# A two-layer decoder with a top-2 mixture of experts: router with a running count, first refill in two transfers, two ring slots handed over sooner

## The chip, the cores and the metric

One core of a Trainium2 chip runs the whole network in one launch. The metric is device time in microseconds, the median of several executions; smaller is better. One further execution was taken with the profiler; all rows below come from it.

## The reference

The input is 256 tokens of width 1024, in float32. Layer 0 mixes tokens with a gated linear recurrence, layer 1 with differential attention; each mixer is followed by a mixture of experts, and the sum goes on to the next layer. The experts of a layer are what matters here:

```python
coarse = softmax(t @ wg + bg)                   # 4 groups, top 1
fine = (t @ we + be).reshape(T, 4, 8)           # 8 experts in the chosen group, top 2
gates = one_hot(top 2) * weights                # 32 columns, two of them not zero
for wgu, wd, g in experts:                      # all 32 experts
    a, u = split(t @ wgu, 2)
    acc += g * ((silu(a) * u) @ wd)
```

With equal scores the first maximum is taken. All weights are float32: an expert has 1024 x 1024 for its first products and 512 x 1024 for its second.

## The kernel before

**Stages.** The order is mixer A, experts of layer 0, mixer B, experts of layer 1, final norm. In the mixers, each float32 weight is split into a rounded high part (ScalarE casts it, `split_high`) and a low rest (VectorE subtracts, `split_low`), and TensorE makes three passes over the parts. Work is written out by hand in program order on every engine, with semaphores between them.

**The ring.** Weights come in units of 2 MB, each issued by SyncE on one queue, into a ring of nine slots. An expert has three units: (e, 0) and (e, 1) are the two halves of its first weights, (e, 2) its second. Unit (e, i) has slot 3(e mod 3) + i. Eleven units are loaded ahead of an expert layer: those of experts 0, 1 and 2 and two of expert 5, where (2, 1) and (2, 2) go to two spare places that other tiles give up late. `first_waits` says for what SyncE waits ahead of each of them; the waits stand in one order, so a unit whose slot is free still waits behind those ahead of it in the list. Slots 3 to 6 also serve the mixers: as buffers for high parts (slots 5 and 6 in A, 3 and 4 in B) and, in A, as scratch for the recurrence (`KF`, `EX`, `OSQ_A`, `OX_A` in slot 6).

**Refills.** After the eleven units, SyncE waits for expert 0's first half of the first products (`up_half`), for the second (`up_done`) and for the second product (`down_done`), and issues unit (3, 0), (3, 1), (3, 2) into the freed slots; from there on a loop does the same for each expert.

**Experts.** An expert has 32 places for tokens. TensorE gathers the tokens with a 0/1 table (`gather`, 16 products on line 821) that VectorE builds from the router's result (`build_dispatch`, line 1708); ScalarE copies the rows (line 1316); TensorE turns them (`turn_rows`, line 828); VectorE multiplies by the gain into `XE` (line 1726); `up` makes the first products (line 839): 32 on the four row blocks of unit (e, 0), then 32 on unit (e, 1); then come silu, product, `down` (line 859) and `combine` (line 871).

**Router.** `first_max` finds the first maximum in ten rows of eight scores, twice: maximum, equality with it, 8 x 10 numbers of (position - 100 x equal), their minimum, equality with the minimum. Each operation waits for the one ahead of it (`own.link`). Then the counts on TensorE (lines 890 to 894) give each token its place.

**Mixer A's end.** For four pairs of heads, `states` leaves the states in PSUM, ScalarE squares them into `OSQ_A` (line 1230), VectorE sums (line 1571), GpSimd makes the reciprocal roots, and VectorE scales and gates into `OX_A` (line 1581), which TensorE turns. Meanwhile TensorE works through the last halves of the weights (`rows_half`, line 644), which wait for `split_low`.

## Time and profile before

| | us |
|---|---|
| median of 3 runs (lowest, highest) | 1155.48 (1155.19, 1156.84) |
| profiled execution: time | 1155.75 |
| profiled execution: span, first to last instruction | 1153.7 |
| busy in the span: TensorE | 889.9 (77%) |
| busy: VectorE | 288.8 (25%) |
| busy: ScalarE | 232.3 (20%) |
| busy: GpSimd | 74.4 (6%) |
| moved by transfers | 444.14 MB, mean 385 GB/s |

The times of the rows are microseconds from the start of the span. PE is TensorE, DVE VectorE, ACT ScalarE, POOL GpSimd, SPq the queue of SyncE. "L839" is line 839 of the kernel before; a row with x32 stands for 32 instructions that follow each other. Ends of matrix products are modelled, so a product's busy time can be a little long.

### The profile page before, as it was taken

How to read it: one execution, taken by the hardware profiler on the slowest of the kernel's cores; microseconds unless marked ns; L12 is line 12 of the kernel's file. 1: busy time of each engine (PE TensorE's matmuls, PEld its weight loads, DVE VectorE, ACT ScalarE, POOL GpSimd, SP SyncE). 2: the span in 40 equal slices, each digit the busy share in tenths (PEclk: the TensorE clock that was granted, in tenths of full speed). 3: DMA queues.
4: the chain of work that ended last, by engine and by line, in shares of the span. 5: the costliest groups of instructions: out<-in, count | busy, mean ns of one | idle time of the engine just before them, and what ended most of it. 6: DMA issues, size and time to landing. Idle time of an engine off the chain costs nothing.

```text
span 1153.7 us, 23269 instructions
## 1 busy us (share of the span) xinstructions
PE 889.9 (77%) x10160; PEld 544.1 (47%) x10160; DVE 288.8 (25%) x626; ACT 232.3 (20%) x435; POOL 74.4 (6%) x139
## 2 busy tenths in 40 slices
PE   7999989866666676667679998997666677666764
PEld 7988855433333333333369886553333333333332
DVE  4765532101101011111166854111111101011011
ACT  4864331100000000000065642110000000000001
POOL 1111000000000000000010021000000000000000
PEclk9999999989989889988989999998989978899799
DMA  9853999999999999999995469999999999999996
GB/s 358 269 230 115 401 346 427 426 428 429 428 428 428 429 428 428 428 429 428 427 389 205 149 267 421 405 425 429 429 429 428 429 428 427 429 428 427 429 430 285
DMA packets 50925, 444.14 MB, mean 385 GB/s; under 512 B 8842, under 2 KB 9028, under 8 KB 26052
## 3 DMA queue, kind: packets, MB, share of 16 engines
q1 hardware_dynamic: 50768, 443.51, 92.6%
q8 instruction: 32, 0.52, 0.2%
q14 instruction: 9, 0.07, 0.0%
q10 hardware_dynamic: 116, 0.03, 0.0%
HBM read 442.48 MB, written 1.05 MB: 384 GB/s over the span
## 4 chain that ended last, share of the span: by engine, by line
DMA 62%; PE 33%; DVE 2%; issue 1%; ACT 1%; POOL 0%; SPq 0%; POOLq 0%; DVEq 0%
DMA ring<-in_expert_w_gu_dram 55%; PE PS L644 17%; PE PS L839 7%; DMA ring<-in_expert_w_down_dram 7%; PE PS L859 2%; PE PS L871 1%; PE PS L821 1%; PE PS L623 1%; PE PS L609 1%; PE PS L692 0%; PE PS L828 0%; PE PS L694 0%; DMA H<-in_x_dram 0%; PE PS L1009 0%; PE PS L696 0%
## 5 line engine op out<-in xcount | busy, mean ns | idle before, releaser
L839 PE MATMUL PS<-ring,WK 128*32 128x256 f32 x4032 | 295.2, 445 | 226.4 <-DMA ring<-in_expert_w_gu_dram 225.2
L839 PEld LDWEIGHTS PS<-ring,WK 128*32 128x32 f32 x4032 | 143.1, 124 | 365.3 <-DMA ring<-in_expert_w_gu_dram 184.4
L1715 DVE TENSOR_TENSOR WK<-WK,PS 128x128 f32<-128x128 f32 x64 | 18.4, 288 | 680.9 <-ACT WK L1320 680.9
L859 PE MATMUL PS<-ring,WK 128*32 128x256 f32 x1984 | 119.4, 380 | 4.7 <-DMA ring<-in_expert_w_down_dram 3.0
L1320 ACT ACTIVATE WK<-PS 128x128 f32<-128x128 f32 x64 | 17.8, 278 | 491.8 <-PE PS L839 491.7
L871 PE MATMUL PS<-WK 32*128 32x256 f32 x1024 | 96.5, 448 | 6.7 <-ACT WK L1324 1.0
L519 POOL TENSOR_TENSOR WK<-WK 128x256 f32<-128x256 f32 x64 | 39.3, 617 | 765.2 <-DVE WK L1708 745.7
L859 PEld LDWEIGHTS PS<-ring,WK 128*32 128x32 f32 x1984 | 63.2, 111 | 50.3 <-DMA ring<-in_expert_w_down_dram 11.0
L644 PE MATMUL PS<-WK_rounded,ring_rounded 128*128 128x256 f32 x304 | 73.1, 284 | 0.0
L821 PE MATMUL PS<-XN,WK 128*32 128x256 f32 x1024 | 71.1, 396 | 2.5 <-issue 1.7
L1506 DVE TENSOR_TENSOR ring_rounded<-ring,ring_rounded 128x2048 fp32r<-128x2048 f32 x27 | 61.8, 2293 | 38.1 <-ACT ring_rounded L1191 38.0
L644 PE MATMUL PS<-XT_rounded,ring_rounded 128*128 128x256 f32 x352 | 64.6, 286 | 1.0 <-DVE ring_rounded L1506 0.7
L871 PEld LDWEIGHTS PS<-WK 32*128 32x128 f32 x1024 | 42.6, 195 | 48.1 <-PE PS L871 32.9
L644 PE MATMUL PS<-ring_rounded,XT_rounded 128*128 128x512 f32 x192 | 64.0, 399 | 0.0
L1316 ACT COPY WK<-PS 128x256 f32<-128x256 f32 x64 | 23.8, 373 | 199.0 <-PE PS L821 199.0
L644 PE MATMUL PS<-ring_rounded,WK_rounded 128*128 128x512 f32 x160 | 62.5, 391 | 0.0
L1191 ACT CAST ring_rounded<-ring 128x2048 fp32r<-128x2048 f32 x27 | 51.6, 1918 | 35.4 <-PE PS L644 35.1
L644 PEld LDWEIGHTS PS<-XT_rounded,ring_rounded 128*128 128x128 f32 x352 | 55.2, 193 | 2.2 <-DVE ring_rounded L1506 1.1
L644 PEld LDWEIGHTS PS<-WK_rounded,ring_rounded 128*128 128x128 f32 x304 | 53.9, 193 | 0.0
L1324 ACT COPY WK<-PS 128x256 f32<-128x256 f32 x64 | 23.8, 373 | 98.4 <-PE PS L859 98.4
L1722 DVE COPY WK<-PS 128x256 f32<-128x256 f32 x64 | 27.0, 423 | 51.0 <-PE PS L849 51.0
L644 PEld LDWEIGHTS PS<-ring_rounded,XT_rounded 128*128 128x128 f32 x192 | 36.1, 188 | 7.8 <-issue 0.7
(256 smaller groups left out, 783.7 us busy)
## 6 DMA issues: line engine op xcount, KB each, us to landing
ring<-in_expert_w_gu_dram SPq DMA_DIRECT2D x126, 2048.0 KB, 40.6
ring<-in_expert_w_down_dram SPq DMA_DIRECT2D x60, 2048.0 KB, 40.3
ring<-in_a_w_in_dram SPq DMA_DIRECT2D x7, 2048.0 KB, 18.6
ring<-in_w_kv_dram SPq DMA_DIRECT2D x4, 2048.0 KB, 21.0
ring<-in_a_w_out_dram SPq DMA_DIRECT2D x2, 2048.0 KB, 13.9
spare<-in_expert_w_gu_dram SPq DMA_DIRECT2D x2, 2048.0 KB, 16.3
spare<-in_expert_w_down_dram SPq DMA_DIRECT2D x2, 2048.0 KB, 8.6
ring<-in_expert_w_down_dram SPq DMA_DIRECT2D x4, 1024.0 KB, 39.0
```

Source lines behind the costliest of these rows:

```text
L519: gp.tensor_tensor(GD[:, buf].rearrange("p t (q c) -> p t q c", q=LANES), PD[:, buf].unsqueeze(2).to_broadcast([P, TB, LANES, CAP]), gate[ ...
L644: op = mm(out, lhs[a], rhs[b], start=first and i == 0, stop=final and i == 2)
L821: last = mm(PS[CAP * q:CAP * (q + 1), B_XG, 0:YL], pd[:, t], XN[:, t, q * YL:(q + 1) * YL], start=(t == 0), stop=(t == TB - 1), tile_posit ...
L839: last = mm(PS[CAP * q:CAP * (q + 1), B_GU, 0:2 * FL].rearrange("p (a f) -> p a f", a=2), xe[:, k % 2, k // 2, :], cw[:, :, q, :], start=( ...
L859: last = mm(PS[CAP * q:CAP * (q + 1), B_Y, 0:YL], HG[:, c * CAP:(c + 1) * CAP], w[:, c, q * YL:(q + 1) * YL], start=(c == 0), stop=(c == L ...
L871: last = mm(PS[:, 2 * t + q // 2, (q % 2) * YL:(q % 2 + 1) * YL], GT[CAP * q:CAP * (q + 1), t * P:(t + 1) * P], YS[CAP * q:CAP * (q + 1), ...
L1191: nc.scalar.copy(high_of(n), half_of(ring, n)).then_inc(w_high, 1)
L1316: nc.scalar.copy(LR, PS[:, B_XG, 0:YL]).then_inc(ss.rows_taken, 1)
L1324: nc.scalar.copy(YS, PS[:, B_Y, 0:YL]).then_inc(ss.y_taken, 1)
L1506: vt(half_of(ring_r, n), half_of(ring, n), high_of(n).bitcast(F32), ALU.subtract).then_inc(w_low, 1)
L1715: vt(HH, HS, PS[:, B_GU, FL:2 * FL], ALU.mult).then_inc(ss.multiplied, 1)
L1722: nc.vector.tensor_copy(GT, PS[:, B_TR, 0:2 * P]).then_inc(ss.turned_taken, 1)
```

## The change

The kernel has seven edits:

1. `first_max` counts equals along each row with a running sum (a scan that `row_keep` sets back at each row's start) and takes the entry where the count is 1 and the score equals the maximum: four linked operations in place of five.
2. `build_dispatch` makes the table of expert 0 by itself and then those of experts 1 and 2; before, it made all three in one instruction.
3. `keep_clocked(n)` puts n small bf16 products, whose result nobody reads, into three pauses of TensorE ahead of expert 0's products: 10, 6 and 8.
4. The first refill (3, 0) is issued in two transfers of 1 MB. The first waits for `first_part`, which TensorE raises behind the second of the four row blocks; the other for `up_half`. TensorE waits for the first transfer (`refill_landed`) ahead of expert 3.
5. In layer 0 unit (2, 0) is second in the list and waits for `extras_ready`, the last reader of slot 6; before, it waited for the last turn of the states.
6. For that, `OSQ_A` goes and `OX_A` moves into the columns of `XN` that hold the values. ScalarE squares the states in four accumulating activations a pair, which leave the sums directly; VectorE's sums go. `states_gated` of the first two pairs waits for the last `states`.
7. In layer 1 unit (1, 0) is third in the list and waits for half 10 of the mixer, where before it was fourth and waited for half 12.

```diff
+        row_keep = sb("row_keep", [P, TB * GROWS * E8])
...
-        OSQ_A = ring[:, 6, 2048:3072].rearrange("p (b c) -> p b c", b=2)
-        OX_A = ring[:, 6, 3072:4096].rearrange("p (b c) -> p b c", b=2)
+        OX_A = [XN[:, :, 512 + 256 * i:768 + 256 * i].rearrange("p b (j v) -> p b j v", j=2) for i in range(2)]
...
                 freed = (ss.up_half, ss.up_done, ss.down_done)
-                for i in range(3):
+                s = unit_slot(l, 0, 0)
+                for part, given_up, arrived in ((0, (first_part, l + 1), refill_landed), (1, (freed[0], 1), landed[s])):
+                    c = slice(2048 * part, 2048 * (part + 1))
+                    sp.wait_ge(*given_up)
+                    sp.dma_start(ring[:, s, c], gu_v[l][:, 3, 0, c]).then_inc(arrived, 16)
+                for i in range(1, 3):
...
-            expert_layer(0, FIRST_UNITS,
+            expert_layer(0, FIRST_UNITS[:1] + FIRST_UNITS[6:7] + FIRST_UNITS[1:6] + FIRST_UNITS[7:],
...
-                          (1, 1): [(proj, 16)], (2, 0): [(ax_psum, 4)], (5, 1): [(first_heads, 1)], (2, 1): [(first_heads, 1)],
+                          (1, 1): [(proj, 16)], (2, 0): [(extras_ready, 2)], (5, 1): [(first_heads, 1)], (2, 1): [(first_heads, 1)],
...
-            expert_layer(1, FIRST_UNITS[:5] + FIRST_UNITS[6:9] + FIRST_UNITS[5:6] + FIRST_UNITS[9:],
-                         {(0, 0): [(half_done, 8)], (0, 1): [(half_done, 10)], (0, 2): [(half_done, 12)], (1, 0): [(half_done, 12)],
+            expert_layer(1, FIRST_UNITS[:2] + FIRST_UNITS[3:4] + FIRST_UNITS[2:3] + FIRST_UNITS[4:5] + FIRST_UNITS[6:9] + FIRST_UNITS[5:6] + FIRST_UNITS[9:],
+                         {(0, 0): [(half_done, 8)], (0, 1): [(half_done, 10)], (0, 2): [(half_done, 12)], (1, 0): [(half_done, 10)], (1, 1): [(half_done, 12)],
...
+            own.link(gp.memset(row_keep[:], 1.0))
+            gp.memset(row_keep[:].rearrange("p (r j) -> p r j", j=E8)[:, :, 0:1], 0.0).then_inc(consts_ready, 1)
...
+            def keep_clocked(n):
+                for _ in range(n):
+                    mm(PS[:, B_Y, 0:P], ones[:], before[:], start=True, stop=True)
...
+                        if k == 1 and part:
+                            last.then_inc(part, 1)
...
                 last.then_inc(ranks_psum, 1)
+                keep_clocked(10)
                 pe.wait_ge(rows_scaled, TB * (l + 1))
...
+                    if refilled:
+                        pe.wait_ge(refill_landed, 16 * (l + 1))
...
                 fetch(0, 0)
+                keep_clocked(6)
                 turn_rows(ss, 1)
-                begin(0, 0, 0, between=lambda: fetch(1, 1))
+                keep_clocked(8)
+                begin(0, 0, 0, between=lambda: fetch(1, 1), part=first_part)
...
             def square_states(p):
                 act.wait_ge(a_psum, p + 1)
-                if p >= 2:
-                    act.wait_ge(a_sums, p - 1)
-                af(OSQ_A[:, p % 2, :], PS[:, 4 + p, :], ACT.Square).then_inc(a_sq, 1)
+                if p:
+                    act.wait_ge(a_sums, p)
+                for i in range(4):
+                    op = af(UNUSED, PS[:, 4 + p, i * P:(i + 1) * P], ACT.Square, accum_out=hsum[:, 4 * p + i:4 * p + i + 1])
+                    if i < 3:
+                        own.link(op)
+                op.then_inc(a_sums, 1)
...
-            def states_summed(p):
-                dve.wait_ge(a_sq, p + 1)
-                red(hsum[:, 4 * p:4 * p + 4], OSQ_A[:, p % 2, :].rearrange("p (i v) -> p i v", i=4), AX, ALU.add).then_inc(a_sums, 1)
-
             def states_gated(p):
...
+                else:
+                    dve.wait_ge(a_psum, 4)
...
                     own.link(vt(tried, src, wide_(top), ALU.is_equal))
-                    own.link(stt(out=tried, in0=tried, scalar=-100.0,
-                                 in1=slot_iota[:, 0:E8].unsqueeze(1).to_broadcast([P, TB * GROWS, E8]), op0=ALU.mult, op1=ALU.add))
-                    own.link(red(first_at.rearrange("p r j -> p (r j)"), tried, AX, ALU.min))
-                    own.link(vt(hot, tried, wide_(first_at), ALU.is_equal))
+                    own.link(nc.vector.tensor_tensor_scan(seen.rearrange("p r j -> p (r j)"), row_keep[:], tried.rearrange("p r j -> p (r j)"),
+                                                          0.0, ALU.mult, ALU.add))
+                    own.link(stt(out=hot, in0=seen, scalar=1.0, in1=tried, op0=ALU.is_equal, op1=ALU.mult))
...
-                build_dispatch(es, 0, 0, GRP)
+                build_dispatch(es, 0, 0, 1)
+                build_dispatch(es, 1, 1, GRP - 1)
```

## Rows read from the trace of the kernel before

**Rows 1.** The page's part 4: shares of the chain that ended last, by engine.

```profile
DMA 62%; PE 33%; DVE 2%; issue 1%; ACT 1%; POOL 0%; SPq 0%; POOLq 0%; DVEq 0%
```

**Rows 2.** Stretches of time: engines' busy time (instructions), granted clock, DMA share, GB/s.

```profile
154.50:157.50 3.00, 1.52 (x21) 0.67 (x20) 2.53 (x15) 0.31 (x2) 0.00 (x0) 1.00 0.63 131
...
161.50:165.50 4.00, 4.00 (x68) 2.18 (x60) 0.06 (x1) 1.93 (x3) 0.81 (x2) 0.97 0.56 145
...
200.00:560.00 360.00, 248.07 (x3361) 122.07 (x3357) 38.89 (x125) 26.31 (x77) 15.41 (x25) 0.91 1.01 428
...
721.50:725.00 3.50, 3.50 (x60) 1.86 (x52) 0.12 (x1) 1.93 (x3) 0.00 (x0) 1.00 0.77 234
```

**Rows 3.** SyncE's issues in order of time: start, us, line, transfer.

```profile
154.98 0.33 SPq L409 DMA_DIRECT2D spare<-in_expert_w_down_dram  x1
162.52 2.92 SPq L406 DMA_DIRECT2D ring<-in_expert_w_gu_dram  x2
...
659.93 0.34 SPq L406 DMA_DIRECT2D ring<-in_expert_w_gu_dram  x1
675.81 0.33 SPq L406 DMA_DIRECT2D ring<-in_expert_w_down_dram  x1
...
714.24 0.33 SPq L409 DMA_DIRECT2D spare<-in_expert_w_down_dram  x1
721.96 2.92 SPq L406 DMA_DIRECT2D ring<-in_expert_w_gu_dram  x2
```

**Rows 4.** Pieces of the chain of work that ended last: start, us, what.

```profile
108.07 10.90 PE PS L644 x48
...
155.79 0.84 issue
...
157.76 0.38 ACT WK L1316
...
158.90 0.44 DVE WK L1726
159.38 3.07 PE PS L839 x32
...
163.31 1.73 PE PS L839 x32
...
718.47 3.42 PE PS L839 x32
```

**Rows 5.** Two lines' instructions: durations in ns (least, median, most), first and last start.

```profile
L753 PE MATMUL PS<-before,ones x10: 219/219/219, 9.8 to 10.3; 128*128 128x128 bf16 x10
...
L1524 DVE TENSOR_TENSOR_SCAN ring<-WK,ring x4: 1193/1214/1659, 42.2 to 67.0; 128x512 f32<-128x512 f32 x4
```

**Rows 6.** VectorE in order of time: start, us, line, operation, [idle before].

```profile
83.33 1.29 DVE L1557 TENSOR_TENSOR ring<-WK,far_decay 128x512 f32<-128x512 f32 x2
...
112.79 2.29 DVE L1506 TENSOR_TENSOR ring_rounded<-ring,ring_rounded 128x2048 fp32r<-128x2048 f32 x1 [2.42 <-ACT ring_rounded L1191]
...
151.95 0.24 DVE L1676 TENSOR_REDUCE WK<-WK 128x10 f32<-128x80 f32 x1
...
153.32 0.24 DVE L1691 SCALAR_TENSOR_TENSOR WK<-WK 128x80 f32<-128x80 f32 x1
...
156.18 0.36 DVE L1708 TENSOR_TENSOR WK<-WK,slot_iota 128x192 f32<-128x192 f32 x1
```

**Rows 7.** ScalarE in order of time, mixer A.

```profile
92.73 1.91 ACT L1191 CAST ring_rounded<-ring 128x2048 fp32r<-128x2048 f32 x1 [7.51 <-PE PS L644]
...
106.37 0.59 ACT L1230 ACTIVATE ring<-PS 128x512 f32<-128x512 f32 x1
```

**Rows 8.** ScalarE's groups by form, mixer B: count, busy us, mean ns, idle before.

```profile
L1374 ACT ACTIVATE ring<-ring,att_s 128x128 f32<-128x128 f32 x16 | 6.4, 397 | 7.5 <-DVE att_s L1811 7.5
L1374 ACT ACTIVATION_READ_ACCUMULATOR ring<-ring,att_s 128x1 f32 x32 | 6.1, 189 | 0.0
```

**Rows 9.** GpSimd in order of time, the first 30 us.

```profile
5.87 0.19 POOL L508 TENSOR_SCALAR ssum<-ssum 128x1 f32<-128x1 f32 x1 [2.33 <-ACT XN L1147]
```

More of the change, by code:

```diff
@@ L127, in trunk @@
         EX = ring[:, 6, 2048:4096]
-        OSQ_A = ring[:, 6, 2048:3072].rearrange("p (b c) -> p b c", b=2)
-        OX_A = ring[:, 6, 3072:4096].rearrange("p (b c) -> p b c", b=2)
+        OX_A = [XN[:, :, 512 + 256 * i:768 + 256 * i].rearrange("p b (j v) -> p b j v", j=2) for i in range(2)]
+        UNUSED = att_s[:, :, :].rearrange("p a b -> p (a b)")
         BC = ring[:, 3, 0:2048]
@@ L169, in trunk @@
         logit, tried, hot1, hot2, rest = (rows_at(1472 + 80 * i) for i in range(5))
-        top1, top2, first_at = (rows_at(1872 + 10 * i, w=1) for i in range(3))
+        top1, top2 = (rows_at(1872 + 10 * i, w=1) for i in range(2))
+        seen = rows_at(832)
         small = WK4[:, 1902:1982].rearrange("p (i t g) -> p i t g", i=10, t=TB)
@@ L190, in trunk @@
         landed = [sem(f"landed{i}") for i in range(NS)]
+        first_part, refill_landed = sem("first_part"), sem("refill_landed")
         spare_landed = [sem(f"spare_landed{i}") for i in range(2)]
@@ L215, in trunk @@
         sc_zero, score_psum, sc_dve = sem("sc_zero"), sem("score_psum"), sem("sc_dve")
-        a_psum, a_sq, a_sums, a_rstd = sem("a_psum"), sem("a_sq"), sem("a_sums"), sem("a_rstd")
+        a_psum, a_sums, a_rstd = sem("a_psum"), sem("a_sums"), sem("a_rstd")
         ax_ready, ax_psum, at_high, at_low = sem("ax_ready"), sem("ax_psum"), sem("at_high"), sem("at_low")
@@ L715, in turn_states @@
                 for i in range(4):
-                    last = tr(PS[:, TURN_A[p], i * P:(i + 1) * P], OX_A[:, p % 2, i * P:(i + 1) * P], ident[:])
+                    last = tr(PS[:, TURN_A[p], i * P:(i + 1) * P], OX_A[p % 2][:, i // 2, i % 2, :], ident[:])
                 last.then_inc(ax_psum, 1)
@@ L829, in turn_rows, with up @@
                 last.then_inc(ss.rows_turned, 1)
-            def up(ss, xe, wa, wb, wait_a, wait_b, count, between=None):
+            def up(ss, xe, wa, wb, wait_a, wait_b, count, between=None, part=None):
                 pe.wait_ge(ss.gather_taken, count)
@@ L908, in spare_home, with begin, step @@
                     return spare[i - 1][:, :].rearrange("p (k n) -> p k n", k=4), (spare_landed[i - 1], 16 * (l + 1))
-                def begin(j, e, third, second=None, between=None):
+                def begin(j, e, third, second=None, between=None, part=None):
                     wa, wait_a = home(j, 0, third)
                     wb, wait_b = second or home(j, 1, third)
-                    up(ss, XE[j], wa, wb, wait_a, wait_b, e + 1, between)
-                def step(j, e, third, last=False, next2=True, before_last=False, third_unit=None, next_second=None):
+                    up(ss, XE[j], wa, wb, wait_a, wait_b, e + 1, between, part)
+                def step(j, e, third, last=False, next2=True, before_last=False, refilled=False, third_unit=None, next_second=None):
                     turn(es, ss, GD[:, j], e + 1)
@@ L942, in expert_layer @@
                 step(1, 1, 0, next_second=spare_home(1))
-                step(2, 2, 0, third_unit=spare_home(2))
+                step(2, 2, 0, third_unit=spare_home(2), refilled=True)
                 with pe.Fori(0, 9) as it:
@@ L1580, in states_gated @@
                         i, h = 2 * b + j, 2 * p + j
-                        op = stt(out=OX_A[:, p % 2, i * P:(i + 1) * P], in0=PS[:, 4 + p, i * P:(i + 1) * P],
+                        op = stt(out=OX_A[p % 2][:, b, j, :], in0=PS[:, 4 + p, i * P:(i + 1) * P],
                                  scalar=hrstd[:, 4 * p + i:4 * p + i + 1], in1=GATE[:, b, h * P:(h + 1) * P],
@@ L1620, in _ @@
             split_low(11)
-            states_summed(0)
             dve.wait_ge(router_landed, 16 * 10)
@@ L1630, in _ @@
             split_low(12)
-            states_summed(1)
             score_near(6)
@@ L1635, in _ @@
             wa_split_low(0)
-            states_summed(2)
-            states_summed(3)
             split_low(14)
@@ L1677, in first_max @@
                     own.link(vt(tried, src, wide_(top), ALU.is_equal))
-                    own.link(stt(out=tried, in0=tried, scalar=-100.0,
-                                 in1=slot_iota[:, 0:E8].unsqueeze(1).to_broadcast([P, TB * GROWS, E8]), op0=ALU.mult, op1=ALU.add))
-                    own.link(red(first_at.rearrange("p r j -> p (r j)"), tried, AX, ALU.min))
-                    own.link(vt(hot, tried, wide_(first_at), ALU.is_equal))
+                    own.link(nc.vector.tensor_tensor_scan(seen.rearrange("p r j -> p (r j)"), row_keep[:], tried.rearrange("p r j -> p (r j)"),
+                                                          0.0, ALU.mult, ALU.add))
+                    own.link(stt(out=hot, in0=seen, scalar=1.0, in1=tried, op0=ALU.is_equal, op1=ALU.mult))
                 dve.wait_ge(block_rstd, TB * (l + 1))
                 dve.wait_ge(logits_psum, l + 1)
+                if l == 0:
+                    dve.wait_ge(consts_ready, 6)
                 flat = logit.rearrange("p r j -> p (r j)")
@@ L1755, in expert_layer, with step @@
                 times_up(1)
-                def step(j, e, last=False, next2=True, before_last=False, next3=True):
+                def step(j, e, last=False, next2=True, next3=True):
                     take_turned(e + 1)
```

## The prediction

> **What bounds the kernel now.** I read the chain of work that ended last first [rows 1]: 62% of it is transfers and 33% TensorE, so the kernel has two kinds of stretch. The reader should then look at the stretches of time with the rate of the transfers [rows 2]. From 200 to 560 us, in the middle of layer 0's experts, 428 GB/s are moved without a break; a unit of 2.097 MB takes 4.9 us at that rate. There TensorE waits for weights, and its clock, or the work between experts, costs nothing. What counts in an expert layer is only how long the stream stands still between its first unit and its last: the last unit's landing starts the next stage, and a pause of the stream is a pause of the whole kernel. Ahead of each expert layer the dense mixer is bound by TensorE, with the stream waiting for slots; pauses there are free so long as the eleven units that are loaded ahead of the first expert are in place in time.
>
> So I looked for pauses that are not free: those behind the last unit loaded ahead, (2,2), until the first refill, (3,0), is at full rate. In layer 0 they lie from 161.5 to 165.5 (145 GB/s), in layer 1 from 721.5 to 725.0 (234 GB/s) [rows 2]. Worked out as lost stream time: 4.0 x (1 - 145/428) = 2.64 us and 3.5 x (1 - 234/428) = 1.59 us.
>
> The queue of issues [rows 3] says why. (3,0) is issued at 162.52 and 721.96, 0.07 us behind the end of the first half of expert 0's first products (159.38 + 3.07 and 718.47 + 3.42 [rows 4]), and a transfer that comes to an empty queue needs time to start: (2,2) was issued at 154.98, and from 154.5 to 157.5 only 131 GB/s x 3 us = 393 KB were moved [rows 2], 0.92 us at full rate, so of the 2.52 us behind the issue at least 1.6 were lost. With a little of the unit ahead of it in those 393 KB I take 1.7. Check: 154.98 + 1.7 + 4.9 = 161.6, where the stall begins.
>
> **The change, part by part.** *First refill in two.* Its first megabyte waits for the first two of the four row blocks of the first half, not for all four. At full clock a half takes 1.73 us (the row at 163.31 in [rows 4]), so the signal comes 0.87 us after its start.
>
> *Small products in pauses.* The same 32 products took 3.07 and 3.42 us at the start of expert 0 and 1.73 us right after [rows 4]: the granted clock had dropped to its lower level after TensorE had stood in short pauses behind the router. The fillers are ten, six and eight bf16 products; the trace has ten of this shape, started within 0.6 us [rows 5]. Ten end about 0.6 us after the counts, inside the 0.84 us pause ahead of the gather; six and eight take some 0.35 and 0.45 us in two pauses in which ScalarE copies (0.38 us) and VectorE multiplies (0.44) [rows 4]. I cost them at nothing; without that cover they would put off the refill by 0.1 to 0.5 us. I expect them to hold the clock, which is at its upper level right before and right after, where TensorE works without such pauses; if not, see the rivals.
>
> *Router.* A search for the first maximum takes 153.32 - 151.95 = 1.37 us for five linked operations, 0.27 each [rows 6]. The new one has four, one of them a scan. The trace's scan has 512 elements and takes 1.21 us [rows 5]; 80 elements cost at least the 0.24 us of their neighbours and at most 1.21 x 80/512 + 0.24 = 0.43. I take 0.33: 1.18 us a search, 0.19 less, 0.38 for two (bounds 0.2 to 0.55). The first dispatch table, built for one expert and not for three (0.36 us [rows 6]), comes some 0.15 us sooner; the other two follow behind it and are not needed until later. Together the products of expert 0 start 0.5 us sooner: 158.85 and 717.94.
>
> *The refill's new time.* 158.85 + 0.87 + 0.07 = 159.8 in layer 0 and 718.9 in layer 1, 2.7 and 3.1 us sooner. What the end gets of it is capped by the stream: (2,2) is still flowing.
>
> *Layer 0.* (2,2) waits for the stream's copy into PSUM on TensorE, which no edit moves, and comes to an empty queue. So it ends at 161.6 as before, 1.8 us behind the refill's issue. The start of 1.7 us is then hidden and the whole 2.64 us are won, and not more. Handing slot (2,0) over sooner, behind the extras (83.33 + 1.29 = 84.6 [rows 6]), moves 4.9 us of transfer into an idle stretch, but the queue is empty again at 154.98 with or without it: worth nothing here.
>
> *Layer 1.* There the queue is full: nine units lie in front of the refill from 675.81 on [rows 3], and 675.81 + 1.7 + 9 x 4.9 = 721.6, where the stall begins [rows 2]. Unit (1,0), sent right behind (0,1) at 659.93, leaves eight. Seven of them ahead of (2,2) take 1.7 + 34.3 us, to 711.8, or 713.5 if the queue runs dry once; both are before (2,2)'s issue at 714.24. So (2,2) ends at 714.24 + 1.7 + 4.9 = 720.8, with the refill issued 1.9 us before. The stream gains 721.5 - 720.8 = 0.7 and the 1.59 us behind: 2.25, and up to 0.3 more, as the old (2,2) ran a little past 721.5. I take 2.4. This hand-over pays.
>
> *Stage A.* Squares of the states move their sums from VectorE to four accumulating activations. The first two sets of four have cover: ScalarE waits 7.5 us for TensorE behind the first and stands idle behind the second too. The last two are tight. They begin at 106.37; two casts of 1.9 us [rows 7] and a VectorE subtraction of 2.3 us [rows 6] follow before TensorE's last weight half, whose products start at 108.07 + 10.90 x 36/48 = 116.25 [rows 4]. With a step p for each activation the half is ready at 106.37 + 8p + 3.8 + 2.3 = 112.5 + 8p, which is late from p = 0.47 us on. The nearest row, an accumulating activation of 128 elements, takes 0.40 us and its read-out, partly behind it, 0.19 [rows 8]; the link adds a wait. Between 0.45 (no stall) and 0.59 (0.9 us) I take 0.48: a stall of 0.1 us. The sums on VectorE that go away had no one waiting on the path. GpSimd's two fills at the start fit in the 2.33 us that it waits there [rows 9].
>
> *Sum.* 2.64 + 2.4 - 0.1 = 4.9 us. The profiled execution has a span of 1153.7 and a time of 1155.75, so 2.05 around it; 1153.7 - 4.9 + 2.05 = 1150.85. The median of the runs is 0.27 under the profiled one: **1150.6 us**, 0.42% faster.
>
> **A rule weighed.** Rows 2 show no start between transfers that are already queued: 360 us at 428 GB/s hold 73 units. The Trainium skill ("DMA: Bandwidth & Descriptors", section "Anatomy of one DMA — SWDGE (gpsimd) path") gives a transfer a fixed cost of about 2.0 us beside its bytes, fitted on another issuing path; read as paid for each transfer, splitting one would cost 2.0 us a layer and the sum would be 0.9 us. The steady stretch speaks against that reading, and it is the second rival below with a price from the rows.
>
> **Rivals.** 1. *The clock drops all the same.* A half then takes about 3.45 us, the signal comes at 1.73, the issues are at 160.65 and 719.7, and the leads over (2,2)'s end are 0.95 and 1.1 us; of the start of 1.7 us, 0.75 and 0.6 are paid. Gain 4.9 - 1.35 = 3.55: 1151.9. For it: the drop came although the pauses that the chain shows there are each under a microsecond [rows 4]. Against: most of that time is now filled.
> 2. *The second half pays a start of its own.* 1.7 us in each layer: gain 1.5, 1154.0, which is no measurable change.
> 3. *The early hand-over in layer 1 fails* because something else still fills the queue up to 721.5: gain 2.5, 1153.0.
> 4. *Slower: stage A.* The linked accumulating activations are far dearer than the nearest row. The place is the last weight half at 116.25; the stall is 8p - 3.8 us and goes straight into the end, since stage A is bound by TensorE and the refills of both layers come later by it. From p = 1.1 us it eats the gain, from 1.4 the kernel is slower by over 0.2%; at 1.5 the time is about 1158.8. Against it: the row of 0.40 us [rows 8].
>
> **How the numbers follow.** Forecast 0.62, first rival 0.18, second 0.10, third 0.05, fourth 0.05. 0.2% is 2.3 us, about what a measurement of this kernel can tell from no change. Forecast, rivals 1 and 3 lie beyond it: faster 0.85; rival 2 is the same: 0.10; rival 4 slower: 0.05. Range: at the low end the runs' own spread (1155.19 to 1156.84 before) and a stall of zero, 1149.2; at the high end rival 3 with a little of rival 1, 1153.3.
>
> **What would show it.** Right: the issues of (3,0) near 159.8 and 718.9, in two transfers; the rate at 420 GB/s or more from 158 to 168 and from 717 to 728; granted clock 1 in expert 0's first products and about 1.8 us for 32 of them; layer 0's last landing some 2.5 us sooner, the end some 4.9. Wrong: a dip between the two halves (rival 2), products of 3.4 us there (rival 1), a wait of TensorE on VectorE's subtraction near 116 (rival 4), (2,2) of layer 1 still ending at 721.8 (rival 3). A stream that stays whole with the end unmoved would refute the first paragraph.

## The result and the profile after

Beside each other on the same chip the changed kernel takes 1153.97 us (median of 20 runs) and the kernel before 1156.55 (20 runs): ratio 0.9978, 95% interval 0.9972 to 0.9985. That is 2.6 us faster, where 4.9 were forecast. The profiled execution has a span of 1151.3 us (before 1153.7).

The stretches of [rows 2] in the changed kernel, with two more around the refills and, as the last two rows, the ones for which the prediction named a rate (last column GB/s):

```profile
154.50:157.50 3.00, 2.85 (x43) 2.00 (x44) 1.75 (x12) 0.68 (x3) 0.00 (x0) 1.00 0.68 186
160.00:163.00 3.00, 3.00 (x52) 1.71 (x44) 0.05 (x1) 1.93 (x3) 0.94 (x2) 1.00 0.93 363
161.50:165.50 4.00, 3.61 (x62) 2.29 (x58) 1.34 (x4) 1.71 (x3) 0.00 (x0) 1.00 0.97 395
200.00:560.00 360.00, 241.96 (x3328) 119.74 (x3320) 38.87 (x125) 25.75 (x76) 15.37 (x25) 0.92 1.01 428
720.00:723.00 3.00, 2.61 (x44) 1.49 (x40) 0.91 (x3) 1.92 (x3) 0.04 (x1) 1.00 0.91 281
721.50:725.00 3.50, 3.11 (x53) 2.18 (x53) 1.35 (x4) 0.81 (x3) 0.00 (x0) 1.00 0.98 403
158.00:168.00 10.00, 9.59 (x168) 6.25 (x172) 2.31 (x10) 2.68 (x5) 1.76 (x3) 1.00 1.02 420
717.00:728.00 11.00, 10.49 (x184) 6.88 (x188) 2.42 (x11) 2.68 (x5) 1.76 (x3) 1.00 0.99 390
```

Where 145 and 234 GB/s stood before, there are 395 and 403: both pauses of the stream are mostly gone. The 420 GB/s that the prediction asked for are reached in layer 0 and not in layer 1 (390, with 281 from 720 to 723). SyncE's queue, to set against [rows 3]:

```profile
154.38 0.33 SPq L412 DMA_DIRECT2D spare<-in_expert_w_down_dram  x1
159.15 1.19 SPq L428 DMA_DIRECT2D ring<-in_expert_w_gu_dram  x2
713.45 0.33 SPq L412 DMA_DIRECT2D spare<-in_expert_w_down_dram  x1
718.25 1.19 SPq L428 DMA_DIRECT2D ring<-in_expert_w_gu_dram  x2
```

The refill is issued 3.4 and 3.7 us sooner by the clock of the trace, 2.8 and 2.9 when counted from the layer's first issue (the whole of this profiled execution runs 0.6 us ahead from its first instructions on, which no edit explains). TensorE between the counts and expert 0, to set against [rows 4]:

```profile
154.65 0.72 PE L625 MATMUL PS<-before,ones 128*128 128x128 bf16 x10
155.44 1.07 PE L835 MATMUL PS<-XN,WK 128*32 128x256 f32 x16
156.44 0.51 PE L625 MATMUL PS<-before,ones 128*128 128x128 bf16 x6
157.27 0.61 PE L625 MATMUL PS<-before,ones 128*128 128x128 bf16 x8
158.02 1.93 PE L853 MATMUL PS<-ring,WK 128*32 128x256 f32 x32
160.63 1.91 PE L853 MATMUL PS<-ring,WK 128*32 128x256 f32 x32
```

The first 32 products of expert 0 take 1.93 us, not 3.07, and the gather comes right behind the ten small products. This part is as forecast. The largest single loss stands 430 us further on, where layer 0 ends. TensorE at this layer switch, first in the kernel before, then in the changed one: the last expert's combining products (x16), the transposes of the normed stream, the first product of mixer B.

```profile
584.34 1.52 PE L871 MATMUL PS<-WK 32*128 32x256 f32 x16 [0.49 <-ACT WK L1324]
589.22 1.54 PE L609 MATMUL PS<-ident,XN 128*128 128x128 f32 x6 [3.36 <-DVE XN L1473]
591.43 2.29 PE L609 MATMUL PS<-ident,XN 128*128 128x128 f32 x10 [0.68 <-issue]
593.99 0.77 PE L644 MATMUL PS<-XT_rounded,ring_rounded 128*128 128x256 f32 x2 [0.26 <-DVE WK_rounded L1485]
```

```profile
582.33 1.52 PE L887 MATMUL PS<-WK 32*128 32x256 f32 x16 [0.49 <-ACT WK L1349]
589.45 3.68 PE L619 MATMUL PS<-ident,XN 128*128 128x128 f32 x16 [5.61 <-issue]
593.39 0.77 PE L658 MATMUL PS<-XT_rounded,ring_rounded 128*128 128x256 f32 x2 [0.26 <-DVE WK_rounded L1510]
```

The transposes' input is there at 587.15 in the changed kernel:

```profile
586.40 0.75 DVE L1498 TENSOR_SCALAR XN<-H,rstd 128x1024 f32<-128x1024 f32 x1
```

Yet TensorE starts only at 589.45, and its idle time is put down to "issue": nothing that the profile shows held it. Before, six transposes ran on time and ten stood behind an "issue" pause. From the start of the combining products to mixer B it is 593.99 - 584.34 = 9.65 us before and 593.39 - 582.33 = 11.06 after: 1.41 us given back.

The difference of the two spans, by stretches:

| stretch | before | after | difference |
|---|---|---|---|
| start to the issue of (0,0) of layer 0 | 77.33 | 76.72 | -0.61 |
| to the landing of unit (7,0) of layer 0 | 143.01 | 141.01 | -2.00 |
| to the last combining products | 364.00 | 364.60 | +0.60 |
| to the first product of mixer B (the switch) | 9.65 | 11.06 | +1.41 |
| to the issue of (0,0) of layer 1 | 51.33 | 51.16 | -0.17 |
| to the landing of (7,0) of layer 1 | 134.98 | 133.13 | -1.85 |
| to the last combining products | 363.86 | 364.13 | +0.27 |
| to the end | 9.54 | 9.49 | -0.05 |

Unit (7,0) is the one whose landing TensorE waits for some 55 us behind the refill; from there on units land 4.90 us apart, so what the refill won is settled there. The -0.61 of the first row is not the change's: in the twelve other traces of kernels with all or most of the change, layer 0 starts at 77.3 to 78.1 us. The +0.60 is a single landing, half of the layer's last unit, which comes 0.63 us late (at 578.22); in layer 1 a unit comes 0.35 us late (at 1135.26).

### The profile page after: what moved, and what is told of

It is laid out like the page before. It is cut to its first block, busy times and chain, and to the rows that moved or that the text cites. A ratio compares the mean times of both kernels' runs of the same rounds, so it can differ in the third digit from the quotient of the medians.

```text
span 1151.3 us, 23390 instructions
## 1 busy us (share of the span) xinstructions
PE 885.3 (77%) x10208; PEld 544.8 (47%) x10208; DVE 286.1 (25%) x620; ACT 235.5 (20%) x463; POOL 75.8 (7%) x141
## 4 chain that ended last, share of the span: by engine, by line
DMA 62%; PE 33%; DVE 2%; issue 1%; ACT 1%; POOL 0%; SPq 0%; POOLq 0%; DVEq 0%
DMA ring<-in_expert_w_gu_dram 54%; PE PS L658 17%; DMA ring<-in_expert_w_down_dram 7%; PE PS L853 7%; PE PS L875 2%; PE PS L887 1%; PE PS L835 1%; PE PS L637 1%; PE PS L619 0%; PE PS L706 0%; PE PS L842 0%; PE PS L708 0%; DMA H<-in_x_dram 0%; PE PS L1030 0%; PE PS L710 0%
## 5 line engine op out<-in xcount | busy, mean ns | idle before, releaser
L887 PE MATMUL PS<-WK 32*128 32x256 f32 x1024 | 93.4, 434 | 6.7 <-ACT WK L1349 1.0
L835 PE MATMUL PS<-XN,WK 128*32 128x256 f32 x1024 | 68.5, 385 | 0.9 <-DVE WK L1746 0.8
```

The costliest lines, as they stand in the source:

```text
L835: last = mm(PS[CAP * q:CAP * (q + 1), B_XG, 0:YL], pd[:, t], XN[:, t, q * YL:(q + 1) * YL], start=(t == 0), stop=(t == TB - 1), tile_posit ...
L887: last = mm(PS[:, 2 * t + q // 2, (q % 2) * YL:(q % 2 + 1) * YL], GT[CAP * q:CAP * (q + 1), t * P:(t + 1) * P], YS[CAP * q:CAP * (q + 1), ...
```

## The experiments

The theory after the result: **code loading**. TensorE's program is loaded in blocks while it runs (the trace of the changed kernel has 33 such loads of 16 KB each, the last at 1144 us). A branch skips the extra expert rounds at the end of layer 0; what follows it is loaded ahead up to a fixed place in the program. The 24 small products are 48 instructions (a weight load and a product each), so the transposes behind the branch slid beyond that place. The rivals: the late transposes come from the refill or another engine; and, for the rest of the shortfall, the start of a transfer that comes to a nearly empty queue, or a start of its own for the second part.

All results in one table: ratio to the kernel before run beside it, with its 95% interval; the transposes that ran ahead of the "issue" pause; then, from each profile, the switch and the stretch from the issue of (0,0) to the landing of (7,0) in both layers, in us.

| kernel | ratio (interval) | ahead | switch | layer 0 | layer 1 |
|---|---|---|---|---|---|
| before | 1 | 6 | 9.65 | 143.01 | 134.98 |
| changed | 0.9978 (0.9972, 0.9985) | 0 | 11.06 | 141.01 | 133.13 |
| without small products | 0.9972 (0.9963, 0.9981) | 6 | 9.64 | 141.04 | 134.88 |
| before + small products | 0.9998 (0.9989, 1.0007) | 0 | 11.07 | 142.43 | 135.77 |
| all wide | 0.9952 (0.9939, 0.9966) | 16 | 8.97 | 141.02 | 132.85 |
| all wide, again | 0.9962 (0.9949, 0.9976) | 16 | 8.97 | 141.43 | 133.80 |
| wide in the pauses only | 0.9981 (0.9972, 0.9989) | 0 | 11.01 | 141.84 | 133.08 |
| before, wide | 0.9992 (0.9983, 1.0) | 16 | 8.97 | 142.10 | 134.44 |
| one refill | 0.9976 (0.9966, 0.9986) | 0 | 11.05 | 141.33 | 134.70 |
| all wide, one refill | 0.9964 (0.9952, 0.9976) | 16 | 8.98 | 141.31 | 132.55 |
| all wide, four parts | 0.9979 (0.9970, 0.9987) | 16 | 8.98 | 143.00 | 135.01 |
| late (1,0) in layer 1 | 0.9982 (0.9973, 0.9991) | 0 | 10.34 | 141.46 | 133.65 |
| all wide, late (2,0) in layer 0 | 0.9962 (0.9949, 0.9976) | 16 | 8.98 | 140.80 | 132.49 |
| all wide, no products in pauses | 0.9965 (0.9951, 0.9978) | 16 | 8.98 | 140.88 | 134.86 |
| all wide, late (2,1) in layer 0 | one run | 16 | 8.98 | 145.64 | 133.45 |
| all wide, unrolled | 1.0013 (1.0003, 1.0023) | 16 | 8.97 | 141.06 | 132.56 |

### The layer switch

**Without small products.** The three calls are taken out of the changed kernel:

```diff
-                keep_clocked(10)
...
-                keep_clocked(6)
...
-                keep_clocked(8)
```

> The changed kernel without its 24 small products a layer. Theory of code loading: TensorE's program is loaded in blocks, the 48 instructions of the small products push the code that follows the skipped extra-rounds branch into a block that is not loaded when layer 0 ends, and TensorE stands until it has come. Without them the place is that of the kernel before: from the last landing of layer 0 to the first product of mixer B 11.2 us instead of 12.6, with six of the sixteen transposes ahead of the pause. In exchange the granted clock falls in the router and the first 32 expert products take 3.1 to 3.4 us again, which puts the refill's two parts 0.7 and 1.3 us later in each layer. Time: as the changed kernel within 0.5 us (-2 to -3 us against before). Rival, that the late transposes have to do with the refill or with another engine: the switch stays at 12.6 us and the time is 1.4 us or so above the changed kernel (-1.2 against before).

Six transposes ran ahead again and the switch is 9.64 us (the expectations count it from the last landing, 1.6 us sooner). So the small products are what lengthened it.

**Before + small products.** The kernel before with `keep_clocked` and those three calls.

> The kernel before with the 24 small products a layer and nothing else of the change. Code loading: the layer switch gets longer, from 11.2 to 12.6 us, no transpose ahead of the pause, though the refill, the router and the hand-overs are as before; the first expert products take 1.75 us instead of 3.07, so that the refill starts 1.3 us sooner in each layer. Time: -2.6 + 1.4 = -1.2 us against before. Rival: the switch stays at 11.2 us, time -2.6 us.

No transpose runs ahead, the switch is 11.07 us, though refill, router and hand-overs are those of before: the rival of another cause is out. Layer 0 gained only 0.58 us and layer 1 lost 0.79, not the 1.3 gained that was expected, though the refill is issued 1.3 and 1.5 us sooner; the time shows no change. Why the earlier issue won so little here is not shown.

**All wide.** Each row of small products becomes two products of 512 columns. The code is 64 instructions shorter than the changed kernel's:

```diff
+            before4 = before[:].unsqueeze(1).to_broadcast([P, 4, P])
...
-            for _ in range(10):
-                mm(PS[:, 2, 0:P], ones[:], before[:], start=True, stop=True, skip_group_check=True)
+            for _ in range(2):
+                mm(PS[:, 2, :], ones[:], before4, start=True, stop=True, skip_group_check=True)
...
-                    mm(PS[:, B_Y, 0:P], ones[:], before[:], start=True, stop=True)
+                    mm(PS[:, B_Y, :], ones[:], before4, start=True, stop=True)
...
-                keep_clocked(10)
+                keep_clocked(2)
```

and the same for 6, 8 and the 8 between the last two experts.

> The changed kernel with every row of small products written as two products of 512 columns (2 for 10, 6 and 8 in the router, 2 for 8 between the last experts, 2 for 10 at the start): 64 instructions fewer ahead of the layer switch. Code loading: at least ten of the sixteen transposes stand in the block that is already loaded, they run as soon as their input is there, and the switch takes 10.6 us instead of 12.6; time 2.0 us below the changed kernel, -4.6 us against before. Rival, that the place of the code has nothing to do with it: switch 12.6 us, time as the changed kernel (-2.6). If the wide products don't hold the granted clock, the first expert products take over 3 us and 2 to 3 us are lost again.

```profile
582.92 1.52 PE L888 MATMUL PS<-WK 32*128 32x256 f32 x16 [0.49 <-ACT WK L1350]
587.80 3.68 PE L620 MATMUL PS<-ident,XN 128*128 128x128 f32 x16 [3.37 <-DVE XN L1499]
591.89 0.77 PE L659 MATMUL PS<-XT_rounded,ring_rounded 128*128 128x256 f32 x2 [0.41 <-DVE WK_rounded L1511]
```

All sixteen transposes start as soon as VectorE has written their input; the "issue" pause is gone, the switch 8.97 us, 2.09 shorter than in the changed kernel. The kernel is 5.5 us faster than before.

**Wide in the pauses only** (the opening row and the one between the last experts stay small) is the control: same wide form, but 12 instructions more than the kernel before.

> The changed kernel with the 24 small products a layer written as six of 512 columns, the rest as it is: 36 instructions fewer than the changed kernel, 12 more than the kernel before. Code loading: in the kernel before, the loaded block ended behind the sixth transpose, that is 12 instructions into them; 12 more ahead of the place leave none or one of them inside, so the transposes stand as in the changed kernel, the switch from the combining products to mixer B takes 11.1 us (before 9.65, all wide 8.97), and the time is that of the changed kernel, -2.6 us against before. Rival, that the wide form as such and not the place of the code gained the last version its 5.5 us: all of it or most of it is seen here too, -5 us.

```profile
582.97 1.52 PE L888 MATMUL PS<-WK 32*128 32x256 f32 x16 [0.49 <-ACT WK L1350]
590.15 3.57 PE L620 MATMUL PS<-ident,XN 128*128 128x128 f32 x16 [5.67 <-issue]
593.98 0.77 PE L659 MATMUL PS<-XT_rounded,ring_rounded 128*128 128x256 f32 x2 [0.26 <-DVE WK_rounded L1511]
```

The pause is back, 11.01 us. The wide form by itself gains nothing.

**Before, wide:** only the opening row and the one between the last experts, in the kernel before.

> The kernel before with nothing but the two rows of small products that it already has (10 at the start, 8 between the last experts) written as two of 512 columns each: 28 instructions fewer ahead of the switch. Code loading: all sixteen transposes run ahead of the load, the switch takes 9.0 us instead of 9.65, and the time is 0.7 us below before. Rival, that wide products gain elsewhere: more than 1.5 us.

The switch is 8.97 us as expected, the median 1.1 us below before. So, counted in instructions against the kernel before: 28 and 16 fewer let all sixteen run ahead, 0 six, 12 and 48 more none. Twelve instructions are just the six transposes. That is what a fixed place in the program predicts; the wide form does not explain it, as it stands in kernels with the pause and without.

The loads themselves say the same. In all seven traces with the pause, TensorE goes on 2.4 to 2.7 us after a load of a block has begun: in the changed kernel at 586.85 and 589.45, in the kernel before at 588.99 and 591.43. In late (1,0), further down, that load begins 0.8 us sooner behind the combining products than in the changed kernel, and the switch is 0.7 us shorter, with the same program on TensorE. With 16 instructions fewer only fourteen transposes lie ahead of the place, but the load, begun at 587.56, is in before the fifteenth is due at 590.85.

**All wide, again,** beside the relatives below:

> The all-wide version once more, beside three relatives. If the gain of 5.5 us is the change's 2.6 and the 2.1 us by which the switch is shorter, the time is -4.7 us against before, the switch 8.97 us again. Rival: a good part of the 5.5 us belonged to that one set of runs, -4 us or less.

4.4 us faster this time, a little under the 4.7 expected: about 5 us together, of which the switch is 2.1 against the changed kernel.

### The refill

**One refill.** The changed kernel with unit (3,0) as one transfer of 2 MB behind `up_half`.

```diff
-                for part, given_up, arrived in ((0, (first_part, l + 1), refill_landed), (1, (freed[0], 1), landed[s])):
...
-                for i in range(1, 3):
+                for i in range(3):
```

> The changed kernel with the first refill as one transfer of 2 MB, issued when the first half of expert 0's products is done. Theory of the start-up: what the stream still loses at the refill is the time from the issue to the first bytes, so that an issue 0.85 us later (159.15 to 160.0) costs 0.85 us in each layer: 1.7 us above the changed kernel, -0.9 against before. Rival of the prediction (the second half pays a start of its own): the split is worth nothing, time as the changed kernel (-2.6).

The issue comes 0.87 us later, and the time is that of the changed kernel. The same edit on the all-wide version:

> The all-wide version with the first refill as one transfer of 2 MB, issued behind the first half of expert 0's products. Theory of the start-up: 0.87 us later in each layer, 1.7 us above the all-wide version; from the traces of the two versions with small products, from the first issue to the first wait for weights, 0.3 us in layer 0 and 1.6 in layer 1. Rival (the second part pays a start of its own): no slower than the all-wide version.

No slower either (0.9964 against 0.9962). The split is worth nothing that these runs can show. But the rival's reason, a start paid by the second part, is not what the traces have: in the changed kernel the first megabyte has landed at 165.56 and the second at 168.04, 2.48 us behind, which is 1 MB at the steady rate (2.45).

**All wide, four parts,** each behind one row block:

```diff
+                for k, arrived in enumerate((refill_landed, refill_landed, refill_landed, landed[s])):
+                    c = slice(1024 * k, 1024 * (k + 1))
+                    sp.wait_ge(*((freed[0], 1) if k == 3 else (first_part, 3 * l + k + 1)))
```

> The version with every small product wide, and the first refill in four transfers of 0.5 MB, each behind one of the four row blocks. Theory of the start-up (what is lost at the refill is the time from its first issue to the first bytes): the first issue comes 0.24 us sooner, up to 0.5 us gained over both layers, -6 us against before. Rival (each part pays a start of its own, or more issues cost the queue more than they gain): slower than the all-wide version (-5.5) by 1 us or more.

The first issue does come 0.45 us sooner, and each layer is 2 us slower. The issues of the all-wide version and of this one, with KB of each and the median us from issue to landing:

```profile
ring<-in_expert_w_gu_dram SPq DMA_DIRECT2D x2, 1024.0 KB, 7.3
```

```profile
ring<-in_expert_w_gu_dram SPq DMA_DIRECT2D x4, 512.0 KB, 8.6
```

These times count the wait behind the parts ahead, so they are no price of a part. By the landings, the whole unit in layer 0 is there 8.66 us after (2,2), 3.75 more than its bytes take, against 1.2 in the all-wide version; in layer 1 the excess is 0.7, and 1.5 more follow on the next unit. The rows of a part are 4 KB instead of 8; whether that, the number of transfers or a block load is the cause was not tried.

**Late (1,0) in layer 1:** the second hand-over undone.

```diff
-(0, 2): [(half_done, 12)], (1, 0): [(half_done, 10)], (1, 1): [(half_done, 12)],
+(0, 2): [(half_done, 12)], (1, 0): [(half_done, 12)],
```

> The changed kernel with unit (1,0) of layer 1 sent as in the kernel before, behind half 12. By the forecast the queue of layer 1 then still flows until 721 and the issue of the refill comes while it flows: the hand-over is worth what was taken for it, 2.4 us, and the time is -0.2 us against before. Rival, that the hand-over moves the transfer into a stretch in which the stream would have caught up anyway: from the first issue of layer 1 to TensorE's first wait for weights 133.1 us as in the changed kernel and not 135, time -2.6 us.

The expectation mis-stated the forecast: of its 2.4 us only the 0.7 by which (2,2) ends sooner hang on the hand-over, the 1.59 of the stall on the refill's issue. Layer 1's stretch is 133.65 us, against 133.1 on average in seven traces with the hand-over (132.49 to 133.80). The difference of 0.6 us lies inside the spread of the seven, and the time cannot resolve it: what the hand-over is worth is not shown.

**All wide, late (2,0) in layer 0:** the first hand-over undone (`(2, 0): [(ax_psum, 4)]`, old order).

> The all-wide version with unit (2,0) of layer 0 handed over as in the kernel before. By the forecast worth nothing: time as the all-wide version within 0.5 us, and from the first issue of layer 0 to the first wait for weights 141.0 to 141.8 us, as with the early hand-over. Rival: the queue is then still busy with (2,0) when the refill is issued; that wait comes later by half a microsecond or more.

140.80 us, ratio unchanged: worth nothing, as forecast.

**All wide, no products in pauses:**

> The all-wide version without the products in the router's pauses: switch 8.97 us as in it (40 instructions or more of the block stay ahead). In layer 1 the granted clock falls as in the three runs without these products (3.3 to 3.6 us for the first 32), the second half of the refill is issued 0.9 us later and the first wait for weights comes 1.9 us later than in the all-wide version (134.9 for 133.0); in layer 0 the clock held in two of the three runs without them. Time 2 us above the all-wide version. Rival, that the clock is off the path since the refill was split: as the all-wide version.

In layer 1 the first 32 products take 3.52 us and (7,0) lands 1.1 to 2.4 us later than in its three relatives of the same set; the ratio moves by 0.0003, less than its interval, so that the 2 us of time that were expected are not shown. In layer 0 the clock held without them. Over all traces without these products, the 32 took 3.07, 1.93, 1.93 and 1.93 us in layer 0 and 3.42, 3.61, 3.27 and 3.52 in layer 1; with them, always 1.93.

### What is left of the stall

A unit is there when the last of the sixteen DMA engines has landed its part, and the trace has the sixteen landings of each transfer. In the steady stretch units follow each other by 4.90 us to within 0.02. Behind the refill of layer 0 they do not: from the end of (2,2) to the end of (3,0) it is 2.55 us more than the bytes take in the kernel before, 1.1 in the changed kernel (162.0, 165.6, 168.0), 1.0 in the all-wide and 1.5 in the changed kernel when these have one refill, though the issue leads the end of (2,2) by 2.87 us in the first of these three and by 2.0 and 2.35 in the others. Single landings behind it come 0.3 to 1.3 us late too, in different places in different traces. In these stretches, and not in the steady one, blocks of TensorE's program are loaded: in the changed kernel one at 161.2, then about every 8 us until 209.5, none from there to 574. Two more runs separate this from the start of a transfer.

**All wide, late (2,1):** the spare unit (2,1) of layer 0 goes last of the eleven.

```diff
-FIRST_UNITS[1:6] + FIRST_UNITS[7:],
+FIRST_UNITS[1:6] + FIRST_UNITS[7:8] + FIRST_UNITS[9:] + FIRST_UNITS[8:9],
```

> The all-wide version with the spare unit (2,1) of layer 0 issued last of the eleven, behind (2,2), so that some five microseconds of transfer are still queued when the first refill is issued; an idle stretch ahead of (5,2) gets longer instead, and the whole should be 3 to 5 us slower than the all-wide version. What is read is only the landing of the refill's first megabyte behind the transfer ahead of it, 2.45 us at the steady rate, 1.1 to 1.2 us more in eight traces with the split refill. Theory of the start-up (a transfer that comes to a queue that is about to run empty loses part of its start): with a longer queue ahead the excess is gone, 0 to 0.2 us. Theory of code loading (a block of TensorE's program is loaded through the same DMA engines at that moment and holds one of the sixteen up): the load still comes at that time and the excess, 0.5 us or more, shows in the transfer under way then.

```profile
155.33 0.33 SPq L412 DMA_DIRECT2D spare<-in_expert_w_down_dram  x1
155.71 0.43 SPq L412 DMA_DIRECT2D spare<-in_expert_w_gu_dram  x1
160.10 1.19 SPq L428 DMA_DIRECT2D ring<-in_expert_w_gu_dram  x2
```

(The expectation's 1.1 to 1.2 us are 1.1 to 1.6 in the eight traces.) (2,2) had landed at 163.20, (2,1) at 168.85, 0.75 us more than its bytes take although it had been queued for 7.5 us; a block was loaded at 163.9. The refill behind it landed with 0.03 us of excess. So in this trace the excess comes at that moment though another transfer is under way, and it is not the start of one. By the two numbers about 0.75 of the 1.1 us would be the load and some 0.4 the start; that is an estimate from one run. The span is 4.4 us longer than the all-wide version's, as expected.

**All wide, unrolled:** the same products with twelve experts written out.

```diff
-                with pe.Fori(0, 9) as it:
+                with pe.Fori(0, 5) as it:
...
+                for e in range(18, 30):
+                    step(e % GRP, e, e // GRP)
```

> The all-wide version in which TensorE's loop over experts 3 to 29 of each layer makes five rounds instead of nine and the twelve experts behind are written out, same products, same order. In the loop no block of TensorE's program is loaded and the units land 4.90 us apart in every trace. Theory that code loads hold up the stream: there will be loads from about 385 to 560 us and again in layer 1, and some of them put a landing 0.3 to 1.2 us late that the stream never wins back, so that the kernel gets 1 to 4 us slower. Rival, that the late landings behind the refill had another cause: 4.90 us apart there too, and the time as the all-wide version but for the layer switch, whose place in the code moves (0 to 2.1 us).

The edit changes TensorE's program alone, so the 26 loads that it adds are blocks of that program. The loads in the whole run, all wide and unrolled, and those of the unrolled one from 400 to 560 us, where the all-wide version has none:

```profile
q8 instruction: 32, 0.52, 0.2%
```

```profile
q8 instruction: 58, 0.95, 0.3%
...
q8 instruction: 10, 0.16, 0.4%
```

The landings that end TensorE's waits around 520 us, all wide, then unrolled:

```profile
517.64 3.19 PE L854 MATMUL PS<-ring,WK 128*32 128x256 f32 x32 [2.87 <-DMA ring<-in_expert_w_gu_dram]
527.42 1.93 PE L854 MATMUL PS<-ring,WK 128*32 128x256 f32 x32 [1.35 <-DMA ring<-in_expert_w_gu_dram]
```

```profile
518.47 3.24 PE L854 MATMUL PS<-ring,WK 128*32 128x256 f32 x32 [2.87 <-DMA ring<-in_expert_w_gu_dram]
529.64 1.93 PE L854 MATMUL PS<-ring,WK 128*32 128x256 f32 x32 [3.02 <-DMA ring<-in_expert_w_gu_dram]
```

Two units take 11.17 us here against 9.78, with a block loaded at 527.4. In layer 0 the late landings sum to 2.5 us, in layer 1 to 2.9, each in a unit in which a block was loaded, while other loads cost nothing. In the fifteen other traces, which have no loads in the steady stretches, none of some 140 units in each lands more than 4.92 us behind the one ahead. The kernel is 1.1 us slower than before by the medians (ratio 1.0013), some 6 us slower than the all-wide version: more than the 1 to 4 expected, in the direction that only the theory of code loading gives.

## Why the prediction was wrong, point by point

**The bound.** Right: the transfers bound the expert layers, and what was won at the refills was still there when TensorE left the layer, less the two late landings of 0.6 and 0.35 us.

**Router, clock, refill's time.** Right in the main. A search takes 1.18 us as taken, the counts come 0.38 us sooner after the layer's first issue, expert 0's products 0.75 sooner (0.5 taken); the clock holds. The refill is 2.76 us sooner in layer 0 (2.7 taken) and 2.94 in layer 1 (3.1). In layer 0, though, only one of four traces without the products shows the low clock. And no time shows a gain from the products: without them the ratio is 0.9972, against 0.9978, and in the all-wide version 0.9965, against 0.9962.

**The step that failed: "I cost them at nothing"**, of the small products, and with it the sum, which has no term for the layer switch. Their time was covered, as argued; their 48 instructions were not looked at as code. They cost 1.41 us of layer switch, 430 us further on, shown by taking them out, by putting them alone into the kernel before, and by shortening other code. In [rows 4] nothing pointed there; the pause of 0.68 us marked "issue" at 591.43 in the trace of before did.

**"The whole 2.64 us are won."** Mis-sized. In the changed kernel's trace layer 0 won 2.00 us, in nine traces with the refill issued at its new time 1.17 to 2.21, 1.84 on average. The issue led the end of (2,2) by 2.87 us, and still 1.1 us were lost at the refill: the stall was not all start-up. Part of it is most likely, by the two runs above, a block of TensorE's program in the same engines, which no earlier issue hides. The start itself was read too short: 1.7 us come from the rate, but by the last landing (2,2) ends 7.55 us behind its issue, 2.65 more than its bytes take, at 162.53 and not at 161.6. The base of these wins, 143.01, is one trace with the low clock; before, wide, with the same refill and the clock up, has 142.10. The times speak for the larger wins: the all-wide version is 4.4 to 5.5 us faster than before, of which 0.7 are its switch. The split itself, a quarter of the earlier issue, won nothing measurable.

**Layer 1, 2.4 us.** Mis-sized likewise: 1.85 in the changed kernel's trace, 1.18 to 2.49 in seven, 1.9 on average. The step on the queue failed: (5,2), the unit ahead of (2,2), was to be done before (2,2)'s issue and lands 2.9 us behind it (716.37, issue at 713.45). So (2,2) ends at 723.58 and not at 720.8, 79.0 us after the layer's first issue where the kernel before has 78.6; over the seven traces it is 77.1 to 79.0. The 0.7 that hung on the hand-over is not shown; what layer 1 won in the changed kernel's trace came behind (2,2). The hand-over of layer 0 is worth nothing, as forecast.

**Stage A, 0.1 us.** There is no wait on VectorE's subtraction; the four activations step by 0.40 us, below the 0.45 to 0.59 of the bounds.

**The sum.** 1.84 + 1.9 - 1.41 = 2.3 us, against 2.6 measured. Rivals 1 and 4 did not come about. Rival 2 names the very time (1154.0), which is luck: the kernel before took 1156.55 us beside it and not 1155.48, its gain of 1.5 us is too small, and the second part pays no start. Rival 3 comes nearest by the gain, 2.5 us, and its sign is there, (2,2) of layer 1 ending no sooner; but by it layer 1 would have won nothing, so its number is luck too.

**The rule weighed.** The Trainium skill ("DMA: Bandwidth & Descriptors", section "Anatomy of one DMA — SWDGE (gpsimd) path"), read as 2.0 us for each transfer, would by an estimate make four parts 6 us a layer dearer than one; the all-wide versions show 1.7 and 2.5 us, and nothing for two parts.

**A rule for the switch.** The Trainium skill ("Runtime: NRT & Kernel Launch", section "Instruction fetch mechanics") says that a program is loaded ahead in sequence in blocks of 256 instructions and that a taken branch to a place not yet loaded waits for its block; the traces agree: in the changed kernel TensorE starts 2.3 us behind its input and 2.6 us behind the start of the load. The same section of the Trainium skill calls the crossing of a block mostly hidden. On TensorE it is, in the unrolled version, where it waits for transfers alone from 400 to 560 us; for a stream that is the bound it is not, 5.4 us over both layers there, and the measurement decides.

## What to carry to other kernels

An instruction added to an engine can cost twice: its time, and its place in the program. Look for idle time marked "issue" behind skipped branches and around layer switches before adding code ahead of them, and write fillers as few wide instructions; here that alone turned 2.6 us into about 5. Where transfers are the bound, every block of program that is loaded beside them can hold up the last of the sixteen engines, so a loop was worth more here than unrolled code; and an issue that led the end of the transfer ahead by 2.0 us won nothing by leading it by 2.9.

## What the runs showed of the hardware

- A 16 KB block of TensorE's program takes 0.9 to 1.4 us through the DMA engines in the changed kernel (33 of them, 0.54 MB). Some of these loads put a landing 0.3 to 1.3 us late, others none.
- TensorE stood 4.9 to 5.7 us behind the skipped branch when nothing ahead was loaded, 1.6 to 2.4 of them behind its input (five traces).
- The spread of the sixteen landings of a unit, once set (1.8 to 2.0 us in layer 0 before, 2.2 to 2.4 after), stays through the stream: no engine catches up while there is no pause.
- With two wide products (512 columns) in each pause the 32 products behind them took 1.93 us in every trace, as with six to ten of 128 columns; without them, in layer 1, 3.27 to 3.61 us.
- Four parts of 0.5 MB, issued 0.45 us sooner than two of 1 MB, made each layer 2 us slower; why stays open.
